# Second layer's MLP expansion: upper weights against both token parts in one 512-column matmul

### What does this kernel compute?

```python
def sq_relu_mlp(h, w1, w2):
    return jnp.square(jax.nn.relu(h @ w1)) @ w2

def trunk_layer(x, xc, mod, mod_c, p, ang_row, ang_col, last):
    ...
    hm = rmsnorm(x, p["g_pre_mlp"]) * (1 + sc2) + sh2
    x = x + ga2 * rmsnorm(sq_relu_mlp(hm, p["w_mlp1"], p["w_mlp2"]), p["g_post_mlp"])
    if not last:
        ...

def first_block(...):
    ...
    for i in range(DEPTH):          # DEPTH = 2; w_mlp1[i] is 1024 x 4096
        ...
        x, xc = trunk_layer(x, xc, mod, mod_c, p, ang_row, ang_col, last=(i == DEPTH - 1))
```

### Which lines change?

In the second layer's expansion each tile of `w_hi` meets `h_hi` and `h_lo`, now held side by side in one tensor, in one matmul of 512 columns that fills a whole PSUM bank: hi*hi in its first half, hi*lo in its second. The matmul of `w_lo` with `h_hi` (256 columns) goes on top of the first half. A chunk is 16 matmuls of 512 and 16 of 256 columns. The halves are added outside PSUM: ScalarE copies the second half into `R`, VectorE adds the first half to it, then ScalarE takes Relu and Square within `R`. Both engines now do this for a chunk before they split the chunk after next, where they did it behind that split.

```diff
@@ -188,7 +188,11 @@
         for section in FILL_SECTIONS[l]:
             add(("mod", *section), ["mod"] * SECTION_CHUNKS)
         add(("out", l), ["out"] * 4)
-        add(("mlp", l), (["up"] * 4 + ["down"] * 4) * GROUPS1)
+        if l == 0:
+            add(("mlp", l), (["up"] * 4 + ["down"] * 4) * GROUPS1)
+        else:
+            add(("mlp", l), ["up"] * 2 + ["up_wide"] * 2 + ["down"] * 4)
+            kinds.extend((["up_wide"] * 4 + ["down"] * 4) * (GROUPS1 - 1))
     add("proj2", ["va_low", "va", "qa", "qa", "ka", "ka"] + ["qb"] * 6 + ["kb"] * 6 + ["vb_low", "vb"] * 3)
     add("gates2", ["gate"] * 8)
     add("mix2", ["a_out"] * 2 + ["b_out"] * 2 + ["mix"] * 4)
@@ -199,9 +203,9 @@
 
 KINDS, FIRST = chunk_kinds()
 N_CHUNKS = len(KINDS)
-ACT_READS = {"qa", "ka", "cf_a", "cf_g", "kv", "q", "nk", "nq", "nv", "sc_x", "sc_b", "up", "va", "vb", "gate", "up_gate",
+ACT_READS = {"qa", "ka", "cf_a", "cf_g", "kv", "q", "nk", "nq", "nv", "sc_x", "sc_b", "up", "up_wide", "va", "vb", "gate", "up_gate",
              "up_val"}
-DVE_READS = {"cf_a", "kv", "q", "nk", "nq", "nv", "sc_x", "sc_c", "sc_b", "out", "down", "qa", "ka",
+DVE_READS = {"up_wide", "cf_a", "kv", "q", "nk", "nq", "nv", "sc_x", "sc_c", "sc_b", "out", "down", "qa", "ka",
              "va", "qb", "kb", "vb", "a_out", "b_out", "mix", "up_gate", "up_val", "down2"}
 
 
@@ -381,11 +385,12 @@
         self.Y = sb("Y", [128, 4, D], f32, mixed)
         mixed.close()
         self.Y_parts = sb("Y_parts", [128, 4 * D], f32r)
-        self.h_hi = sb("h_hi", [128, KT * NT_ALL], f32r)
         scratch = ExitStack()
+        sb("before_hs", [128, KT * NT_ALL], f32, scratch)
         self.hs = sb("hs", [128, KT * NT_ALL], f32, scratch)
         scratch.close()
-        self.h_lo = sb("h_lo", [128, KT * NT_ALL], f32r)
+        self.h_both = sb("h_both", [128, 2, KT * NT_ALL], f32r)
+        self.h_hi, self.h_lo = self.h_both[:, 0, :], self.h_both[:, 1, :]
         gates = ExitStack()
         self.GA = sb("GA", [128, 4, D], f32, gates)
         gates.close()
@@ -475,6 +480,16 @@
 def run_loop(eng, times):
     return eng.Fori(0, times)
 
+
+
+def squared_count(l, i, j):
+
+
+    if l == 0:
+        return i * 4 + j + 1
+    if isinstance(i, int) and i == 0:
+        return (1, 2, 4, 6)[j]
+    return i * 8 + 2 * j
 
 
 def feed_hi(k, act, c, halves=(0, 1)):
@@ -714,6 +729,29 @@
             middle()
         if j == 0 and last_first:
             last.then_inc(k.s(last_first), 1)
+    last.then_inc(k.chunk_mm, 1)
+
+
+def to_features_wide(k, pe, c, h, middle=None, waits=True):
+
+
+    if waits:
+        chunk_waits(k, pe, c)
+    for j in range(2):
+        bank = 2 * c.pair + j
+        steps = [(kt, "hi") for kt in range(KT)] + [(kt, "lo") for kt in range(KT)]
+        for kt, w in steps if j == 0 else [(kt, w) for kt in range(KT) for w in ("hi", "lo")]:
+            if j == 0 and kt in (0, 4):
+                (hi_wait if w == "hi" else half_wait)(k, pe, c, kt // 4)
+            at, tok = kt * 256 + j * 128, kt * NT_ALL
+            if w == "hi":
+                pe.matmul(k.banks(bank, 2 * SEQ).rearrange("p (a n) -> p a n", a=2), k.w_hi[:, c.slot, at:at + 128],
+                          k.h_both[:, :, tok:tok + SEQ], start=kt == 0, stop=False)
+            else:
+                last = pe.matmul(k.banks(bank, SEQ), k.w_lo[:, c.slot, at:at + 128], h["hi"][:, tok:tok + SEQ],
+                                 start=False, stop=kt == KT - 1)
+        if j == 0 and middle:
+            middle()
     last.then_inc(k.chunk_mm, 1)
 
 
@@ -1357,10 +1395,12 @@
         if first and l == 1:
             second_tile_pair(k, pe, at(0), h, "mlp1")
         for j in range(2 if first else 0, 4):
+            if l == 1:
+                to_features_wide(k, pe, at(j), h, waits=(first, j) != (True, 2),
+                                 middle=(lambda: pair_turned(k, pe)) if (first, j) == (True, 2) else None)
+                continue
             to_features(k, pe, at(j), h, KT, 256, 2, n, NT_ALL,
-                        waits=(l, first, j) != (1, True, 2),
-                        middle=(lambda: pair_turned(k, pe)) if (l, first, j) == (1, True, 2) else
-                        (lambda: pe_mod_step(k, pe, MLP_TURNS[j - 1], 4)) if last and l == 0 and j in (1, 2) else None)
+                        middle=(lambda: pe_mod_step(k, pe, MLP_TURNS[j - 1], 4)) if last and l == 0 and j in (1, 2) else None)
         k.wait(pe, "hidden", l, i * 4 + 3)
         if last and l == 0:
             pe.wait_ge(k.s("row_block"), TWO_ROW_BLOCKS)
@@ -2003,22 +2043,32 @@
     def group(at, i, first, last):
         for j in range(4):
             c, paired = at(j), first and l == 1 and j < 2
-            if not paired:
+            if l == 0:
                 feed_hi(k, act, c + 2)
             if last and l == 0 and j in (1, 2):
                 act_mod_step(k, act, MLP_TURNS[j - 1], 4)
-            if paired:
-                act.wait_ge(k.s("first_mm"), 2)
+            if l == 1 and not paired:
+                act.wait_ge(k.chunk_mm, c.value(lambda m: m + 1))
+                act.activation(k.R[:, j % 2, 2 * n:4 * n].rearrange("p (t n) -> p t n", t=2),
+                               k.ps[:, 2 * c.pair:2 * c.pair + 2, n:2 * n], ACT.Copy).then_inc(k.act_read, 1)
+                act.wait_ge(k.dve_read, c.value(lambda m: DVE_READ_COUNT[m]))
+                act.activation(k.R[:, j % 2, 0:2 * n], k.R[:, j % 2, 0:2 * n], ACT.Relu).then_inc(k.s("squared"), 1)
+                k.wait(act, "squared", l, squared_count(l, i, j) - 1)
             else:
-                act.wait_ge(k.chunk_mm, c.value(lambda m: m + 1))
-            if j >= 2:
-                k.wait(act, "hidden", l, i * 4 + (j - 1))
-            act.activation(k.R[:, j % 2, 0:2 * n].rearrange("p (t n) -> p t n", t=2),
-                           k.ps[:, 4 + 2 * j:6 + 2 * j, 0:n] if paired else k.two(c, n),
-                           ACT.Relu).then_inc(k.act_read, 1)
-            act.wait_ge(k.act_read, c.value(lambda m: ACT_READ_COUNT[m]))
+                if paired:
+                    act.wait_ge(k.s("first_mm"), 2)
+                else:
+                    act.wait_ge(k.chunk_mm, c.value(lambda m: m + 1))
+                if j >= 2:
+                    k.wait(act, "hidden", l, i * 4 + (j - 1))
+                act.activation(k.R[:, j % 2, 0:2 * n].rearrange("p (t n) -> p t n", t=2),
+                               k.ps[:, 4 + 2 * j:6 + 2 * j, 0:n] if paired else k.two(c, n),
+                               ACT.Relu).then_inc(k.act_read, 1)
+                act.wait_ge(k.act_read, c.value(lambda m: ACT_READ_COUNT[m]))
             act.activation(k.R[:, j % 2, 0:2 * n], k.R[:, j % 2, 0:2 * n],
                            ACT.Square).then_inc(k.s("squared"), 1)
+            if l == 1 and not paired:
+                feed_hi(k, act, c + 2)
             if first and l == 0 and j == 0:
                 act.wait_ge(rows_in(k), 32)
                 act.activation(condition_rows(k), condition_rows(k), ACT.Silu).then_inc(k.s("cond"), 1)
@@ -2795,15 +2845,27 @@
     dve.wait_ge(k.s("y0"), 4 if l == 0 else 6)
     c0 = FIRST["mlp", l]
 
+    def sums(c, j):
+
+
+        dve.wait_ge(k.act_read, c.value(lambda m: ACT_READ_COUNT[m]))
+        upper, lower = (k.R[:, j % 2, at:at + 2 * SEQ].rearrange("p (t n) -> p t n", t=2) for at in (0, 2 * SEQ))
+        dve.tensor_tensor(upper, k.two(c, SEQ), lower, ALU.add).then_inc(k.dve_read, 1)
+
     def group(at, i, first, last):
         for j in range(4):
             if not (first and l == 1 and j < 2):
-                feed_lo(k, dve, at(j + 2))
-            k.wait(dve, "squared", l, i * 4 + (j + 1))
+                if l == 1:
+                    sums(at(j), j)
+                else:
+                    feed_lo(k, dve, at(j + 2))
+            k.wait(dve, "squared", l, squared_count(l, i, j))
             r, cols = k.R[:, j % 2, 0:2 * n], 2 * j * n
             o.link(dve.tensor_copy(k.g_hi[:, cols:cols + 2 * n], r))
             dve.tensor_tensor(k.g_lo[:, cols:cols + 2 * n], r, k.g_hi[:, cols:cols + 2 * n].bitcast(f32),
                               ALU.subtract).then_inc(k.s("hidden"), 1)
+            if l == 1 and not (first and j < 2):
+                feed_lo(k, dve, at(j + 2))
             if l == 0 and j < 3:
                 row_slot(k, dve, o, SLOTS_A_GROUP * i + j)
             if last and l == 1 and j == 0:
```

### Where does the old version spend its time?

How to read it: one execution, slowest core, us unless ns; L and a number is a source line. 1 busy time by engine, 2 the same in 40 slices (tenths; PEclk the granted TensorE clock), 3 DMA queues, 4 the chain that set the end, 5 groups by cost and what they waited for, 6 DMA issues and landing times.

```text
span 1418.9 us, 21856 instructions
## 1 busy us (share of the span) xinstructions
PE 1383.9 (98%) x8630; PEld 1194.0 (84%) x8630; DVE 1001.1 (71%) x1521; ACT 674.3 (48%) x1060; POOL 83.4 (6%) x125
## 2 busy tenths in 40 slices
PE   6999999999999999999999999999999999999997
PEld 4887767888888888889867899888998999899996
DVE  3777576676876756679785765577996546786867
ACT  4422366641321314465276644466545664654544
POOL 0000000010001011000000450000000000000000
PEclk9999999999999999999999999999999999999999
DMA  9521460343736647345313455555444434455453
GB/s 381 199 80 68 181 247 19 149 164 119 263 122 224 210 163 311 130 150 210 119 46 119 178 180 192 199 200 193 167 161 178 164 123 175 149 179 195 161 208 119
DMA packets 39510, 241.06 MB, mean 170 GB/s; under 512 B 4496, under 2 KB 4928, under 8 KB 15488
## 3 DMA queue, kind: packets, MB, share of 16 engines
q1 hardware_dynamic: 28624, 198.92, 38.1%
q0 software_dynamic: 10800, 40.92, 8.4%
HBM read 238.75 MB, written 1.07 MB: 169 GB/s over the span
## 4 chain that ended last, share of the span: by engine, by line
PE 87%; DVE 6%; ACT 4%; DMA 2%; issue 1%; SPq 0%; DVEq 0%; ACTq 0%
PE ps L710 44%; PE ps L760 18%; PE ps L793 5%; PE ps L677 2%; PE ps L730 2%; PE ps L822 2%; DVE w_lo L500 1%; PE ps L851 1%; PE ps L1092 1%; DMA w<-in_stream 1%; PE ps L1290 1%; PE ps L906 1%; ACT w_hi L490 1%; PE ps L1274 1%; PE ps L1014 1%
## 5 line engine op out<-in xcount | busy, mean ns | idle before, releaser
L710 PE MATMUL ps<-h_hi,w_hi 128*128 128x256 f32 (+1 forms) x1488 | 443.6, 312 | 1.4 <-DVE h_lo L2974 0.9
L500 DVE TENSOR_TENSOR w_lo<-w,w_hi 128x1024 fp32r<-128x1024 f32 x332 | 393.2, 1228 | 71.6 <-ACT w_hi L490 67.5
L490 ACT ACTIVATE w_hi<-w 128x1024 fp32r<-128x1024 f32 x332 | 333.0, 1053 | 224.7 <-DMA w<-in_stream 224.6
L710 PE MATMUL ps<-h_lo,w_hi 128*128 128x256 f32 (+1 forms) x1488 | 439.6, 309 | 0.0
L710 PE MATMUL ps<-h_hi,w_lo 128*128 128x256 f32 (+1 forms) x1488 | 356.7, 309 | 0.0
L710 PEld LDWEIGHTS ps<-h_hi,w_hi 128*128 128x128 f32 x1488 | 283.7, 191 | 18.0 <-issue 2.1
L710 PEld LDWEIGHTS ps<-h_lo,w_hi 128*128 128x128 f32 x1488 | 283.9, 191 | 15.1 <-issue 0.5
L710 PEld LDWEIGHTS ps<-h_hi,w_lo 128*128 128x128 f32 x1488 | 249.9, 191 | 14.4
L760 PE MATMUL ps<-w_hi,g_hi 128*128 128x512 f32 x344 | 134.7, 391 | 2.0 <-DVE g_lo L3008 0.7
L760 PE MATMUL ps<-w_hi,g_lo 128*128 128x512 f32 x344 | 133.9, 389 | 0.0
L760 PE MATMUL ps<-w_lo,g_hi 128*128 128x512 f32 x344 | 120.9, 389 | 0.0
(11 more groups left out here) (368 smaller groups left out, 1970.5 us busy)
## 6 DMA issues: line engine op xcount, KB each, us to landing
w<-in_stream SPq DMA_DIRECT2D x176, 1024.0 KB, 4.8
hf<-in_mod_blocks POOLq DMA_DIRECT2D x38, 512.0 KB, 3.9
SW<-in_mod_blocks POOLq DMA_DIRECT2D x18, 512.0 KB, 4.9
U<-in_start SPq DMA_DIRECT2D x4, 1024.0 KB, 15.1
GA<-gates POOLq DMA_DIRECT2D x6, 512.0 KB, 4.7
w<-in_start SPq DMA_DIRECT2D x2, 1024.0 KB, 7.8
w<-in_stream SPq DMA_DIRECT2D x4, 512.0 KB, 9.8
GA<-in_start SPq DMA_DIRECT2D x2, 1024.0 KB, 14.0
```

Of the source, the lines that this page charges most:

```text
L490: act.activation(k.w_hi[:, c.slot, half], k.w[:, c.slot, half], ACT.Copy).then_inc(k.hi_done, 1)
L500: dve.tensor_tensor(k.w_lo[:, c.slot, half], k.w[:, c.slot, half], k.w_hi[:, c.slot, half].bitcast(f32), ALU.subtract).then_inc(k.lo_done, 1)
L710: last = pe.matmul(k.banks(2 * c.pair, n, j * (512 if tiles == 2 else n)), w[a][:, c.slot, at:at + 128], h[b][:, kt * stride:kt * stride + n],
```

### What were the times without the change?

| | before |
|---|---|
| median of 3 runs | 1421.1 us |
| profiled execution, its own time | 1420.91 us |
| its span in the trace | 1418.9 us |
| PE busy | 1383.9 us (98%), 8630 matmuls |
| DVE busy | 1001.1 us (71%) |
| ACT busy | 674.3 us (48%) |
| granted TensorE clock | 0.999 |
| chain that ended last | PE 87%, DVE 6%, ACT 4%, DMA 2%, issue 1% |

### Did it help?

New time over old: 1.0015, so close to no change.

The changed kernel takes 1423.33 us (median of 19 runs), the kernel before 1421.25 us in the same session (19 runs): a ratio of 1.0015, 95% interval 1.0009 to 1.0022. The profiled execution took 1423.79 us, its span is 1421.9 us.

What follows compares the result with a forecast made beforehand. TensorE was taken to bound the stage, its chain of waits running without a gap. 1421.1 - 2.95 (cheaper matmuls) + 0.3 (stall at the last contraction) gave the predicted 1418.5 us, range 1417.6 to 1420.3.

Steps and rivals of the forecast that it cites:

- a wide matmul saves 0.013 us against two narrow ones: Second layer's expansion: one wide matmul 0.227 us, two narrow 0.240; 0.21 us less per chunk, 2.95 us over 14 chunks.
- nothing waits in the first three groups: Expansion chunks: next w_hi whole at 4.6 us, wanted at 5.55; w_lo at 6.2, first used at 7.4.
- a VectorE round so much longer than a chunk that TensorE waits: Expansion: hand-overs stretch VectorE's 5.5 us round beyond slack; each of 14 chunks waits some 0.4 us, ending at 1424 us.
- a matmul that is dearer over two runs of columns: Expansion: a wide matmul over two separate column runs could cost more than over one, bringing time back towards 1421 us.
- all added work lies beside the path, bar a stall of 0.3 us at the last contraction: Behind a chunk's end: copy 0.60, sum 0.69, Relu and Square 0.63 each, off the path; only 0.3 us stall.
- the sine and the exponential push the third chunk's work back by about 2 us: Last group, ScalarE: sine 2.26 us, exponential about 1.5, between split and next copy; some 2 us delay, 0.3 us stall.

### Why was the prediction wrong?

The main cause of the measured loss of 2.1 us: after the last expansion chunk VectorE reaches the first sum of the tail (the step behind the last contraction, which adds up its product and prepares the next block) 12.1 us behind the start of that contraction, where it took 8.6 us before. TensorE therefore stands still for 2.81 us ahead of the next block's first transposes, and its clock falls behind that wait to half, so that the last nine matmuls of the contraction, which stand behind the transposes, take 3.66 us instead of 2.1. With both delays of VectorE taken away (sine and exponential moved ahead of the last group, the old order of split and sum in that group) and all wide matmuls kept, the kernel took 1419.05 us, 2.3 us faster than before the change.

- **That a wide matmul saves 0.013 us against two narrow ones: right in kind, too large in size.** Forecast were 5.55 us for a chunk and 2.95 us in all. Four chunks took 22.42 us, 5.61 each against 5.76, so 2.1 us in all. Where wide matmuls follow each other they take 0.227 us, as in the first layer; in a chunk's second half, where they alternate with narrow ones, a pair takes 0.353 us instead of 0.346. Eight such pairs in each of 14 chunks are the missing 0.8 us. Why a pair is dearer was not tried.
- **That nothing waits in the first three groups: right.** TensorE is busy for all of the second group's 22.42 us, and the chain of waits lies on it alone until the last group's first chunk ends. The two rivals named there, a VectorE round so much longer than a chunk that TensorE waits and a matmul that is dearer over two runs of columns, did not come about.
- **That all added work lies beside the path, bar a stall of 0.3 us at the last contraction: this step failed.** In place of the 0.3 us, 4.4 us were lost (from 2.3 us under the time before, without the delays, to 2.1 us over it), and not at that contraction's start but at the next block's first transposes and behind them. The step asked whether the next weights and the hidden parts reach TensorE in time, and they do: the last contraction starts without a wait that the trace lists. It did not ask what else stands in VectorE's program behind the moved splits. There it is the first sum of the tail. Its product was whole at 940.47 us, and it began at 944.06, because the splits of three chunks of weights (6.8 us) stood ahead of it where there had been two; before the change it began 0.2 us behind its product. In the Trainium skill, the page "TensorE: Matmul & The Clock Gate" (section "Architectural detail: the array is 16× 32×32, not 1× 128×128") says that VectorE takes its instructions strictly in order; the trace agrees, with 3.6 us between the product and the sum.
- **That the sine and the exponential push the third chunk's work back by about 2 us: right, but charged at the wrong place.** ScalarE's copy of the third chunk out of PSUM did start late (928.13 us, 1.8 us behind the fourth chunk's first matmul at 926.36, where it is 0.2 us in the second group), and the delay passed through to the same sum. With the two moved ahead of the last group, the sum came 10.8 us behind the contraction's start instead of 12.1, and the kernel took 1420.55 us.
- **The fall of the clock was not in the sum at all.** Behind the wait the granted clock is 0.54 for 3.7 us, and those nine matmuls take 3.66 us that otherwise take 2.1. With three matmuls that compute nothing put into the wait, VectorE as late as ever, the clock stayed at 1.00 and the kernel took 1421.44 us. So of the way from 2.3 us under the time before (no delay) to 2.1 us over it, the delays are 2.7 and the clock 1.7. The rows of the changed kernel give the same: 2.81 us of wait, and 3.66 - 2.09 = 1.6 us in the nine matmuls. The Trainium skill, on the same page "TensorE: Matmul & The Clock Gate" (section "What's actually happening"), lists two states of the clock, 1.2 and 2.4 GHz; the rows agree: 512 columns in 0.427 us, the step between starts behind the wait, are 1.2 GHz, and the step of 0.227 us elsewhere belongs to the upper one.

The two delays have no fixed share each: with either taken away alone (1420.55 us with the sine and exponential moved, 1420.78 us with the old order in the last group, against 1421.33 us before) the loss was gone and the nine matmuls ran at full clock, but a gain is not shown (both intervals 0.9989 to 1.0007). The new order with narrow matmuls moved the sum by 0.8 us and the median by 0.6 us, with an interval of the ratio that contains 1 (0.9995 to 1.0013), so what the order costs by itself stays open, between a gain of 0.7 us and a loss of 1.8.

### What carries over to other kernels?

When work is moved behind something on an engine that is not the bottleneck, look not only at who waits for the moved work but at what stands next in that engine's program, above all at the last turn of a loop, where the next instruction belongs to another stage. Slack is to be read at the stage's end, not in its steady state: here the loop had slack in every group, and the tail had none. A wait of TensorE may cost more than its length, by what the clock takes back behind it: here 1.7 us on top of a wait of 2.81. A last turn of its own, with the old order of the work and the next block's small work moved ahead of it, kept the gain of the loop here (1419.05 us).

### What did the runs show of the hardware?

- TensorE's granted clock held at 1.00 behind a wait of 1.70 us ahead of the transposes and fell to 0.54 behind one of 2.81 us at the same place. The fall came about 1 us after the transposes had begun (0.98 from 954.80 to 955.90 us, 0.54 from there to 959.60), and it cost 1.7 us. With three matmuls of no use in the wait it stayed at 1.00.
- On fp32r a matmul of 512 columns followed by one of 256 takes 0.353 us as a pair where the two alternate, and 0.227 + 0.119 = 0.346 us where eight of each follow one another.
- A matmul of 512 columns on plain fp32 took 5.15/6 = 0.86 us at full clock, in two records of the trace each, against 0.227 us on fp32r.
